# Both masks of a scores step as one product on VectorE, two buffers for the gate's tanh, and the post-norm's last pass one step later, in a hybrid attention layer on 8 cores

**Trace summary.** How to read it: one execution, slowest core, us unless ns; L and a number is a source line. 1 busy time by engine, 2 the same in 40 slices (tenths; PEclk the granted TensorE clock), 3 DMA queues, 4 the chain that set the end, 5 groups by cost and what they waited for, 6 DMA issues and landing times.

```text
span 1764.1 us, 27148 instructions; the slowest of 8 cores (1758.1 to 1764.1 us)
## 1 busy us (share of the span) xinstructions
PE 1531.3 (87%) x9154; PEld 786.2 (45%) x9154; DVE 964.3 (55%) x1669; ACT 553.3 (31%) x1046; POOL 388.1 (22%) x367
## 2 busy tenths in 40 slices
PE   1933576999998999999998999999998999999996
PEld 1521234444554446444554446444554446444442
DVE  5243342565646565565646565565646565561734
ACT  2422231333423323333423323332433333331110
POOL 3132120331113211331113211331113211330101
PEclk9966787999999999999999999999999999999998
DMA  9997698323552246323552236323552234223542
GB/s 209 172 156 175 86 139 202 114 85 109 170 188 89 95 128 212 123 84 113 174 180 96 94 127 218 113 84 120 172 180 92 89 136 175 103 85 120 190 157 106
DMA packets 62344, 240.77 MB, mean 136 GB/s; under 512 B 7481, under 2 KB 7769, under 8 KB 61551
## 3 DMA queue, kind: packets, MB, share of 16 engines
q1 hardware_dynamic: 54962, 199.14, 34.0%
q0 software_dynamic: 7248, 39.88, 12.9%
HBM read 240.60 MB, written 38.80 MB: 158 GB/s over the span
## 4 chain that ended last, share of the span: by engine, by line
PE 70%; DVE 12%; issue 8%; DMA 3%; ACT 2%; POOL 2%; another core or an unknown queue 1%; DVEq 1%; SPq 0%; POOLq 0%; ACTq 0%
PE PB L534 47%; PE PB L766 16%; DMA WS<-wi_s 3%; DVE OGB L1096 2%; DVE LNS L932 1%; PE PB L558 1%; DVE LNS L933 1%; DVE TOK L1142 1%; DVE AT L1128 1%; ACT SGF L922 1%; DVE TOK L1115 1%; DVE SGF L1120 1%; DVE U L1080 1%; PE PB L721 1%
## 5 line engine op out<-in xcount | busy, mean ns | idle before, releaser
L534 PE MATMUL PB<-HT,WS 128*128 128x512 bf16 x3392 | 787.7, 384 | 24.6 <-DMA WS<-wi_s 16.3
L534 PEld LDWEIGHTS PB<-HT,WS 128*128 128x128 bf16 x3392 | 321.0, 99 | 400.3 <-issue 62.4
L766 PE MATMUL PB<-WS,AT 128*128 128x512 bf16 x1328 | 306.1, 381 | 22.1 <-DVE TOK L1142 11.3
L478 POOL TENSOR_TENSOR LNS<-LNS,C 128x1 f32<-128x1 f32 (+1 forms) x97 | 141.5, 1459 | 827.6 <-DVE LNS L937 827.4
L1120 DVE SCALAR_TENSOR_TENSOR SGF<-SGF,PB 128x512 f32<-128x512 f32 x176 | 120.8, 686 | 265.9 <-ACT SGF L922 265.9
L495 POOL TENSOR_TENSOR PT<-PT,C 128x512 bf16<-128x512 bf16 x126 | 164.1, 1316 | 416.9 <-ACT PT L911 406.8
L922 ACT ACTIVATE SGF<-PB 128x512 f32<-128x512 f32 x176 | 104.9, 596 | 409.3 <-PE PB L534 302.4
L766 PEld LDWEIGHTS PB<-WS,AT 128*128 128x128 bf16 x1328 | 127.2, 98 | 174.4 <-issue 37.2
L946 DVE SCALAR_TENSOR_TENSOR TOK<-TOK,LNS,LNC 128x1024 f32<-128x1024 f32 x96 | 138.6, 1443 | 25.3 <-POOL LNS L478 25.0
L534 PE MATMUL PB<-W_OUT,OT 128*128 128x512 bf16 x512 | 123.5, 397 | 32.8 <-ACT OT L904 32.8
L806 ACT ACTIVATE HT<-PB 128x1024 bf16<-128x1024 bf16 x64 | 65.5, 1023 | 220.4 <-PE PB L558 220.4
(11 more groups left out here) (136 smaller groups left out, 1367.6 us busy)
## 6 DMA issues: line engine op xcount, KB each, us to landing
WS<-gu_s SPq DMA_DIRECT2D x176, 512.0 KB, 3.5
WS<-wd_s SPq DMA_DIRECT2D x88, 512.0 KB, 3.2
WS<-wi_s SPq DMA_DIRECT2D x63, 512.0 KB, 4.0
TOK<-x SPq DMA_DIRECT2D x32, 512.0 KB, 8.9
out<-TOK POOLq DMA_DIRECT2D x32, 512.0 KB, 3.8
gu_s<-w_gu POOLq DMA_DIRECT2D x22, 512.0 KB, 13.5
wd_s<-w_fd POOLq DMA_DIRECT2D x11, 512.0 KB, 27.5
LNC<-lnv SPq DMA_DIRECT2D x6, 512.0 KB, 39.7
```

The lines of the kernel that those rows point to most:

```text
L478: pool.tensor_tensor(out=L[:, 14:15], in0=L[:, 14:15], in1=C32[0:L.shape[0], C_NH:C_NH + 1], op=ALU.pow).then_inc(g_rs, 1)
L534: ins = pe.matmul(o, lhsT=l, rhs=r, start=(idx == 0), stop=(idx == n - 1))
L766: ins = pe.matmul(PB[own + j][:, :], lhsT=AT[:, fc, j * 128:(j + 1) * 128], rhs=W[:, w0:w0 + 512], start=(fc == 0), stop=(fc == NFC - 1))
```

**Old kernel.**

| | before |
|---|---|
| time, median of 3 | 1766.37 us (1765.06 to 1767.57) |
| profiled execution | 1765.64 us, span 1764.1 us |
| TensorE busy | 1531.3 us, 87% |
| VectorE busy | 964.3 us, 55% |
| ScalarE busy | 553.3 us, 31% |
| GpSimd busy | 388.1 us, 22% |
| share of the chain that ended last | TensorE 70%, VectorE 12%, issue 8%, DMA 3% |
| GpSimd mask products (L495) | 126, busy 164.1 us, 1152 ns median, 2142 ns at most |
| last pass of a norm (L946) | 96, 1285 ns median, 2021 ns at most |
| tanh into SGF (L922) | 176, busy 104.9 us |

**Computes.**

```
mix = hybrid_mixer(h, ...)              # h @ w_in, attention || GLA, @ w_out
h   = layer_norm(ALPHA * h + mix)       # "n1" then "m1" in the kernel
a   = silu(h @ w_gate) * (h @ w_up)     # "gg" then "gp" in the kernel
h   = layer_norm(ALPHA * h + a @ w_down)

# inside the attention, for each block of 128 queries:
valid  = (dist >= 0) & (dist < 128) & (kj >= 0)
s_band = where(valid, s_band - slope * dist, -1e30)   # current and previous 128 keys
p = sink_softmax(concat([s_meta, s_band]))
```

**Modification.** The masks leave GpSimd. A new step `mk` stands after the gate or up half that follows a scores step; in it VectorE multiplies both halves of `PT` with both masks, which lie side by side in `C16`, in one product of 128x1024. `pv` waits for its semaphore. `SGF` becomes two buffers, so a tanh waits for the product of two gates before and no longer for that of the last. In the tile's order `m1` moves from before `o` and the half behind it to after them. The first block's list gets the same steps by hand.

```diff
 def tile_steps(b, j):
     half = ("half", 0, 0)
-    s = [("sc", b, 2 * j), half, ("kt", b, j), ("am", b, j), half]
+    s = [("sc", b, 2 * j), half, ("mk", b, 2 * j), ("kt", b, j), ("am", b, j), half]
     s += [("ot", b, j - 1)] if j > 0 else []
     s += [half, ("pv", b, 2 * j), half]
     s += [("op", b, j - 1), ("n1", b, j - 1)] if j > 0 else []
-    s += [("sc", b, 2 * j + 1), half]
+    s += [("sc", b, 2 * j + 1), half, ("mk", b, 2 * j + 1), ("o", b, j), half]
     s += [("m1", b, j - 1)] if j > 0 else []
-    s += [("o", b, j), half, half, ("pv", b, 2 * j + 1), ("og", b, j), half]
+    s += [half, ("pv", b, 2 * j + 1), ("og", b, j), half]
     return s
...
-        SGF = sb("SGF", [128, TB], F32)
+        SGF = [sb(f"SGF{i}", [128, TB], F32) for i in range(2)]
...
 # GpSimd
-                elif kind == "sc":
-                    n = 8 * b + i
-                    n0 = 2 * n - min(n, 2)
-                    nt = 1 if n < 2 else 2
-                    for t, m in ((0, MCUR), (1, MPREV))[:nt]:
-                        on.wait_ge(m_c16, 16)
-                        on.wait_ge(a_pt, n0 + t + 1)
-                        v = PT[:, t, :].rearrange("p (g q) -> p g q", g=4)
-                        pool.tensor_tensor(out=v, in0=v, in1=m.unsqueeze(1).broadcast_to([128, 4, 128]),
-                                           op=ALU.mult).then_inc(g_pt, 1)
...
 # TensorE, step pv
-                    on.wait_ge(g_pt, n0 + (2 if t > 0 else 1))
+                    on.wait_ge(d_pt, n + 1)
...
 # ScalarE, step gg
-                    on.wait_ge(d_at, n)
-                    act.activation(out=SGF[:], in_=PB[4 if i % 2 == 0 else 6][:, :], func=AF.Tanh, scale=0.5).then_inc(a_sg, 1)
+                    on.wait_ge(d_at, n - 1)
+                    act.activation(out=SGF[i % 2][:], in_=PB[4 if i % 2 == 0 else 6][:, :], func=AF.Tanh, scale=0.5).then_inc(a_sg, 1)
...
 # VectorE (gg and gp read and write SGF[i % 2] likewise)
+                elif kind == "mk":
+                    n = 8 * b + i
+                    nt = 1 if n < 2 else 2
+                    on.wait_ge(m_c16, 16)
+                    on.wait_ge(a_pt, 2 * n - min(n, 2) + nt)
+                    v = PT[:, 0:nt, :].rearrange("p t (g q) -> p t g q", g=4)
+                    dve.tensor_tensor(out=v, in0=v, in1=C16[:, B_CUR:B_CUR + 128 * nt].rearrange("p (t q) -> p t q", t=nt).unsqueeze(2)
+                                      .broadcast_to([128, nt, 4, 128]), op=ALU.mult).then_inc(d_pt, 1)
```

More of the change, by code:

```diff
@@ L111, in first_order @@
     steps += [("xl", 1, j) for j in range(4)] if nblk > 1 else []
-    steps += e("sc0", "qg0", "qg1", "pv0", "sc1", "kg0", "kg1", "pv1", "sc2", "vg0", "pv2", "vg1", "sc3", "rg0", "pv3", "rg1")
-    steps += e("sc4", "kt0", "am0", "pv4") + n0("ln", 0) + [("sc", 0, 5), ("o", 0, 0)] + n0("m0", 0) + [("pv", 0, 5), ("og", 0, 0)]
-    steps += e("sc6", "kt1", "am1", "ot0", "pv6", "op0", "n10", "sc7") + [("o", 0, 1)] + e("m10", "pv7", "og1", "c10")
+    steps += e("sc0", "qg0", "qg1", "mk0", "pv0", "sc1", "kg0", "kg1", "mk1", "pv1", "sc2", "vg0", "mk2", "pv2", "vg1", "sc3", "rg0")
+    steps += e("mk3", "pv3", "rg1", "sc4", "kt0", "am0", "mk4", "pv4") + n0("ln", 0) + e("sc5") + [("o", 0, 0)] + e("mk5")
+    steps += n0("m0", 0) + e("pv5", "og0", "sc6", "kt1", "am1", "ot0", "mk6", "pv6", "op0", "n10", "sc7") + [("o", 0, 1)]
+    steps += e("mk7", "m10", "pv7", "og1", "c10")
     steps += e("kt2", "am2", "ot1", "op1", "n11", "t10") + [("o", 0, 2)] + e("m11", "og2", "c11")
@@ L359, in build @@
         (d_set, d_meta, d_ls, d_lv, d_lt, d_lo, d_vp, d_vs, d_qg, d_kg, d_vg, d_r, d_rg, d_am, d_u, d_sbf, d_og, d_rd, d_ost,
-         d_h1, d_sg, d_at, d_hr) = (sem(n) for n in (
+         d_h1, d_sg, d_at, d_hr, d_pt) = (sem(n) for n in (
             "d_set", "d_meta", "d_ls", "d_lv", "d_lt", "d_lo", "d_vp", "d_vs", "d_qg", "d_kg", "d_vg", "d_r", "d_rg", "d_am", "d_u",
-            "d_sbf", "d_og", "d_rd", "d_ost", "d_h1", "d_sg", "d_at", "d_hr"))
-        g_set, g_rs, g_se, g_ss, g_pt = (sem(n) for n in ("g_set", "g_rs", "g_se", "g_ss", "g_pt"))
+            "d_sbf", "d_og", "d_rd", "d_ost", "d_h1", "d_sg", "d_at", "d_hr", "d_pt"))
+        g_rs, g_se, g_ss = (sem(n) for n in ("g_rs", "g_se", "g_ss"))
         NDSET = 8
@@ L1119, in _ @@
                     on.wait_ge(a_sg, n + 1)
-                    dve.scalar_tensor_tensor(out=SGF[:], in0=SGF[:], scalar=1.0, in1=PB[4 + 2 * (i % 2)][:, :], op0=ALU.add,
+                    dve.scalar_tensor_tensor(out=SGF[i % 2][:], in0=SGF[i % 2][:], scalar=1.0, in1=PB[4 + 2 * (i % 2)][:, :], op0=ALU.add,
                                              op1=ALU.mult).then_inc(d_sg, 1)
@@ L1127, in _ @@
                         on.wait_ge(m_wb[c], 16)
-                    dve.scalar_tensor_tensor(out=AT[:, i, :], in0=SGF[:], scalar=0.5, in1=PB[5 + 2 * (i % 2)][:, :], op0=ALU.mult,
+                    dve.scalar_tensor_tensor(out=AT[:, i, :], in0=SGF[i % 2][:], scalar=0.5, in1=PB[5 + 2 * (i % 2)][:, :], op0=ALU.mult,
                                              op1=ALU.mult).then_inc(d_at, 1)
```

**Effect.** Run time went down by 0.76%.

The changed kernel took 1752.72 us (median of 4, 1751.53 to 1756.88) against 1766.97 us before in the same runs: ratio 0.9924, 95% interval 0.9904 to 0.9944, which is 13.4 us less by the ratio and 14.25 us by the medians. In a second set of runs the ratio was 0.9946 (0.9929 to 0.9964). In the first set of experiments one die, mostly cores 0 to 3, ran at a lower clock than the other, so their times are given as ratios to the kernel before on the same chip or as the median of cores 4 to 7 over the executions in which their clock held, and what they did to a tile is read from cores and blocks whose clock held.

The account below looks back on a forecast made before the run. TensorE was taken to set the pace, held by VectorE's chain. Per tile 0.74 + 0.80 us less 0.65 to 1.28 us, likely 0.65 us, over 21 tiles gave 13 to 14 us: 1751.5 us, 8 in 10 between 1743 and 1761.

Parts of the forecast that it names:

- the chain on VectorE decides: Second half of each later tile: TensorE's second wait ends an all-VectorE chain, so what counts is how much earlier VectorE ends.
- removing TensorE's wait before `pv`: Second half of a tile: removing this first wait of 1.17 us alone only lengthens the second, of 1.34 us.
- 0.74 us of the norm's last pass: VectorE's chain: the pass took 2.02 us beside GpSimd's masks, its twin 1.276 us; about 0.74 us comes back.
- the 0.80 us wait for the tanh: VectorE's chain: this wait goes, since the tanh has its own buffer and the moved norm pass covers it.
- The price of the mask product: New 1024-column product on VectorE: up to 1.28 us at the f32 rate, an estimated 0.65 us at double rate.
- The sum for a tile: Net gain in each of 21 tiles: 0.26 us at worst, 0.89 us at best, about 0.65 us likely.
- The likeliest case: Net gain of about 0.65 us a tile, 13 to 14 us over 21 tiles.
- In the first block perhaps 2 us come back: First block: GpSimd's masks hold up the inverse square roots; perhaps 2 us return, the rest hides behind the output weights' load.
- the rest of a block stays as it was: Outside the changed chain: ScalarE and the front and down stages stay as they are.
- The total: Whole kernel: 1751.5 us, 8 in 10 between 1743 and 1761; chance 0.89 of faster by over 0.2%.

**Why the prediction was right in its total, and which steps of it missed.**

**Main cause.** VectorE runs one chain in the second half of a tile, from the post-norm over the gate, the linear attention's state and pv's division to the gated product, and TensorE can't start the next tile's second scores before that ends. The change shortened the chain between two gate products from 5.37 to 4.16 us, 1.21 us a tile, and a block from 197.13 to 193.48 us; the kernel went from 1766.97 to 1752.72 us. Most of it came from the later place of the norm's last pass: with the masks left on GpSimd and the other two parts in, the chain was 4.52 us and the time 0.9924 of the kernel before (0.9884 to 0.9963). With the masks moved alone the chain was 5.05 us and the time 1.0028 of the kernel before (0.9989 to 1.0068). With all of the change but the second tanh buffer, a block took 193.50 us, as with it.

**That the chain on VectorE decides, and that removing TensorE's wait before `pv` (the product of the values with the masked scores) alone only lengthens its next wait, for the gated product: right.** With only the masks moved, the wait before `pv` was gone and the other one was 2.34 us (1.34 us before), in two tiles of three. With the whole change it was 1.44 us, a little longer than before, as forecast.

**That 0.74 us of the norm's last pass and the 0.80 us wait for the tanh come back: right in size.** The norm pass fell from 2.02 to 1.28 us, and did so with the masks moved alone. The Trainium skill, in "SBUF — State Buffer", section "Who interferes with whom", says that a VectorE instruction with two SBUF inputs contends with a GpSimd one that reads SBUF. The trace agrees: 2.02 us beside GpSimd's masks, 1.28 us without them, and the masks themselves 3.25 us for two beside the pass, 2.27 us for two without it. The tanh wait of 0.80 us went. The prediction gave it two reasons, the buffer of its own and the moved norm pass; only the second did anything, as the block without the second buffer shows. Three gains were not forecast: the instruction behind the up product starts 0.09 us before that product ends, where it had started after the wait, the state copy gave 0.11 us, and the step of the first gate product 0.08 us.

**The price of the mask product: bounds of 0.65 to 1.28 us, and the low end was right.** It took 0.684 us (mean of 62), and 0.60 us of the chain. The Trainium skill, in "VectorE: DVE Perf Modes", section "The perf-mode tier table", has a two-input product of bf16 in SBUF at two results a cycle, one of f32 at one. The trace agrees for bf16: 1024 columns took 0.684 us, about half of the 1.28 us of the norm pass, which is another two-input instruction on 1024 f32 columns.

**The sum for a tile: the step that failed first.** It was put at 0.65 us, 0.89 us at best, and came to 1.21 us. The likeliest case has a product of 0.89 us in it, and it cost 0.60 us; the other 0.27 us are the gains not forecast. Start to start: 0.74 (norm pass) + 0.89 (up product and tanh wait) + 0.11 (state copy) + 0.08 (gate product) - 0.60 (mask product) - 0.01 (state update) = 1.21 us.

**"In the first block perhaps 2 us come back", and nothing else there changes: missed.** The copy that opens block 1's attention came at 254.5 us, 0.8 us later than before. GpSimd also issues DMA transfers, and the prediction left out that its waits for the exponentials had held these back. Without the masks it had issued three more weight casts and half of the output weights by 37 us on core 5, where before the first of these four came at 63.8 us, and the other half was ready for scaling at 142.9 to 148.5 us instead of 133.4 to 138.8 us. With the casts held back as before, on another chip, block 1's copy came at 243.7 us instead of 254.2 us, and block 2's at 448.3 us instead of 453.6 us.

**That the rest of a block stays as it was: the clock was left out.** TensorE's two waits of 1.17 and 1.34 us became one of about 1.45 us, and the granted clock fell to half more often: 39 drops in place of 14 on eight cores over 960 us, each worth 1.69 us. Behind the wait for the gated product there were 23 in place of 3. That the joined wait causes them is argued from this count; no run shows it alone, and with the masks left on GpSimd and the same wait of 1.45 us one core had no drop in five blocks and another two in each.

The total, 1752.7 us for 1751.5 us forecast, is so close by luck, because two errors cancelled: 25.5 us came from the tiles, not 13 to 14, and about half was given back.

**What to carry to other kernels.**

When an engine waits twice in a row, follow the chain that ends the second wait: with the masks moved alone a first wait of 1.17 us went and a tile gained 0.32 us. Count the drops of the clock before and after, since they can take back part of a gain. Put independent work of one engine between a hand-over to another engine and the use of its answer: here a norm pass of 1.28 us covered a tanh, and a second buffer added nothing. Before freeing an engine that also issues transfers, look at what its waits were holding back: here letting them go delayed block 2 by about 5 us.

**What the runs showed of the hardware that was not expected.**

Short idle stretches of TensorE can be followed by half its clock. Behind a wait of 2.34 us, with the masks moved alone, one core ran at a granted clock of 0.52 and then 0.63 of full speed for the next two stretches of 2 us; behind a second wait of 2.34 us, 25 us later, it did not. Behind 1.45 us it happened in some tiles and in most not. Drops also stood inside the down projection, before and after the change, behind a run of four short waits for VectorE (0.95, 0.22, 0.22 and 0.22 us). The first and last of them before the change, and the window behind, on core 4:

```profile
815.86 0.38 PE L766 MATMUL PB<-WS,AT 128*128 128x512 bf16 x1 [0.95 <-DVE TOK L1142]
...
817.65 2.03 PE L766 MATMUL PB<-WS,AT 128*128 128x512 bf16 x5 [0.22 <-DVE TOK L1142]
```

```profile
818.00:820.00 2.00, 2.00 (x10) 0.98 (x8) 1.79 (x5) 0.00 (x0) 0.58 (x1) 0.50 0.00 0
```

Each drop made its block about 1.69 us longer.

A collision between VectorE and GpSimd moves with the order of the steps: the masks on GpSimd cost the norm pass 0.74 us in one order and the two 128x128 state copies 0.95 us in the other.
